# A two-layer hybrid diffusion step: other plan for the work beside the attention

## The edit

- The 8 copies of the transposed attention output per layer that stand beside the attention are done by VectorE; the 4 in the tail stay on ScalarE.
- The small Fourier groups `fp` are placed between the large ones `fe` and `fo`, one after each of the first three, and the fourth after the first `cv`.
- `act_decay` runs in two parts at units 30 and 32 in place of one at unit 31; the rows `w0` and `w1` on VectorE move one unit up.
- In the plan, `HOLD["slab"]` is 2.0 instead of 0.6 and `HOLD["at"]` 1.2 instead of 1.6, so groups behind them may be given the other bank or another order.
- TensorE waits for the ABt tiles by name before the first `fp`, `fe` and `fo`.

```diff
-HOLD = {... "slab": 0.6, "at": 1.6, "tr": 1.9,
+HOLD = {... "slab": 2.0, "at": 1.2, "tr": 1.9,
...
         if n < 3:
             early += [("vo", (9 + n,), 0), ("vo", (9 + n,), 1)]
-    early += [("fp", (0, c), None) for c in range(2)]
+            early.append(("fp", (n // 2, n % 2), None))
     for nt in range(NT):
         early += [("cv", (0, nt), 0), ("cv", (0, nt), 1)]
-        if nt < 2:
-            early.append(("fp", (1, nt), None))
+        if nt == 0:
+            early.append(("fp", (1, 1), None))
...
-           22: "a1", ..., 28: "w0", 29: "w1", 30: "A1", ...}
+           22: "a1", ..., 27: "w0", 28: "w1", 30: "A1", ...}
-W_AT = 31
+W_AT = [30, 32]
...
+            if it.kind == "at":
+                put(dve, u if UNITS[u][1] == 0 else u + 1, ("at", it))
+                continue
...
-            sp.wait_ge(self.g_wi, l + 1)
+            sp.wait_ge(self.g_wi, 2 * (l + 1))
...
             c, p = it.args[0], 0 if it.kind == "fe" else 4
+            if c == 0 and half in (0, None):
+                self.pe_channels(pe, l, range(4 + p, 8 + p))
...
                 pe.wait_ge(self.d_dft, 16)
+                self.pe_channels(pe, l, range(4))
...
+    def pe_channels(self, pe, l, tiles):
+        for t in tiles:
+            ab = the(l, "ab", t)
+            pe.wait_ge(self.s_free[ab.bank], ab.n + 1)
...
-            if u == W_AT:
-                self.act_decay(act, l)
+            if u in W_AT:
+                self.act_decay(act, l, W_AT.index(u))
...
-    def act_decay(self, act, l):
-
+    def act_decay(self, act, l, d):
         act.wait_ge(self.g_w0, l + 1)
         v = self.t1[:].rearrange("p (t x) -> p t x", x=128)
-        for r, tiles in ((0, slice(1, 4, 2)), (32, slice(0, 3, 2))):
-            act.activation(out=v[r:r + 4, tiles, :], in_=v[r:r + 4, tiles, :], func=AF.Exp)
-            ins = act.activation(out=v[r:r + 4, 4:12, :], in_=v[r:r + 4, 4:12, :], func=AF.Exp)
-        ins.then_inc(self.g_wi, 1)
+        r, tiles = ((0, slice(1, 4, 2)), (32, slice(0, 3, 2)))[d]
+        act.activation(out=v[r:r + 4, tiles, :], in_=v[r:r + 4, tiles, :], func=AF.Exp)
+        act.activation(out=v[r:r + 4, 4:12, :], in_=v[r:r + 4, 4:12, :], func=AF.Exp).then_inc(self.g_wi, 1)
...
+        elif kind == "at":
+            tile = AITEMS[4 * it.args[0]]["q0"] // 128 + it.args[1]
+            dve.wait_ge(self.s_full[it.bank], it.n + 1)
+            dve.tensor_copy(out=self.attnT[:, :, tile * 128:(tile + 1) * 128],
+                            in_=bank[:].bitcast(BF16).rearrange("p (i c) -> p i c", c=128)[:, 0:4, :]).then_inc(
                 self.s_free[it.bank], 1)
```

More of the change, by code:

```diff
@@ L143 @@
 SLAB_SLOT = [1, 1, 1, 3, 4, 3, 4, 3, 4, 3]
-HOLD = {"ab": 1.6, "vo": 1.9, "fe": 1.6, "fo": 2.4, "fp": 1.3, "cv": 3.4, "gf": 1.6, "pf": 1.0, "slab": 0.6, "at": 1.6, "tr": 1.9,
+HOLD = {"ab": 1.6, "vo": 1.9, "fe": 1.6, "fo": 2.4, "fp": 1.3, "cv": 3.4, "gf": 1.6, "pf": 1.0, "slab": 2.0, "at": 1.2, "tr": 1.9,
         "kt": 2.0}
@@ L224 @@
 ROWS_AT = {8: "min", 9: "logf", 10: "sum0", 11: "sum1", 12: "sum2", 14: "a", 15: "max0", 16: "max1", 19: "max2", 21: "negm",
-           22: "a1", 23: "a2", 24: "a3", 25: "a4", 28: "w0", 29: "w1", 30: "A1", 32: "A2", 33: "A3", 34: "A4"}
+           22: "a1", 23: "a2", 24: "a3", 25: "a4", 27: "w0", 28: "w1", 30: "A1", 32: "A2", 33: "A3", 34: "A4"}
 TR_AT = 23
-W_AT = 31
+W_AT = [30, 32]
 P_SIDE, A_SIDE, A_TAIL, M_SIDE = [], [], [], []
@@ L2029, in dve_side @@
             dve.scalar_tensor_tensor(out=buf[:], in0=buf[:], scalar=1.0, in1=bank[:], op0=ALU.add, op1=ALU.mult).then_inc(
+                self.s_free[it.bank], 1)
+        elif kind == "at":
[3 more added lines that the diff above has]
+                            in_=bank[:].bitcast(BF16).rearrange("p (i c) -> p i c", c=128)[:, 0:4, :]).then_inc(
                 self.s_free[it.bank], 1)
```

## The program it belongs to

```python
z = h @ w_in
qa, ka, va, qm, km, vm, om, gm, fu, bg = split(z)
attn = _attend(qa, keys, vals)                     # A) 8 query heads, 4 key/value heads
qk = silu(_short_conv(concat([qm, km]), conv_w))   # B) mLSTM inputs
hm = sigmoid(om) * rmsnorm(_mlstm_bidir(...))
fo = fft2(fu, axes=(positions, channels)).real     # C) Fourier mixing
g_a, g_m, g_f = split(sigmoid(bg), 3)
merged = g_a * (attn @ w_pa) + g_m * (hm @ w_pm) + g_f * (fo @ w_pf)
x = x + gate1 * (merged @ w_out)
```

## The kernel as it stood

| | before |
|---|---|
| three timed executions | 1813.95, 1816.66, 2036.06 us |
| median | 1816.66 us |
| profiled execution: its own time | 1814.87 us |
| its span on the slowest core (others 1806.6 and up) | 1813.3 us |
| PE busy | 1659.1 us (91%) |
| ACT busy | 732.7 us (40%) |
| DVE busy | 692.1 us (38%) |
| chain that ended last, PE's share | 79% |

### One profiled run, no edit

The page is one execution under the profiler, slowest core; times in us unless marked ns, Lnnn a source line. Parts: engine busy times, 40 slices in busy tenths (PEclk is TensorE's granted clock), DMA queues, the critical chain, the costliest instruction groups (busy, mean ns, idle before and its releaser), DMA issues.

```text
span 1813.3 us, 29627 instructions; the slowest of 8 cores (1806.6 to 1813.3 us)
## 1 busy us (share of the span) xinstructions
PE 1659.1 (91%) x10584; PEld 781.1 (43%) x10584; DVE 692.1 (38%) x1121; ACT 732.7 (40%) x1176; POOL 414.6 (23%) x443
## 2 busy tenths in 40 slices
PE   5687888989999999999998788898989999999999
PEld 4333434444444444444443343334444444444454
DVE  2573742345535221221228465334553532111111
ACT  4557756633426311111325687664342631111111
POOL 1381100036560011111016500003656102000100
PEclk8798999999999999999999899999999999999999
DMA  9936594892566189779171324158146529451812
GB/s 229 148 126 93 78 138 82 147 232 40 65 168 75 18 117 127 101 97 88 47 136 42 55 43 60 47 115 219 40 55 184 62 32 102 52 58 17 97 49 58
DMA packets 196957, 169.59 MB, mean 94 GB/s; under 512 B 57984, under 2 KB 184320, under 8 KB 194256
## 3 DMA queue, kind: packets, MB, share of 16 engines
q0 software_dynamic: 153072, 95.59, 42.3%
q1 hardware_dynamic: 43744, 72.11, 12.6%
HBM read 229.08 MB, written 34.19 MB: 145 GB/s over the span
## 4 chain that ended last, share of the span: by engine, by line
PE 79%; DVE 6%; issue 5%; ACT 4%; POOL 3%; DMA 2%; another core or an unknown queue 0%; SPq 0%; DVEq 0%; ACTq 0%; POOLq 0%
PE bank L1422 25%; PE bank L1450 13%; PE bank L1104 9%; PE bank L1395 4%; PE bank L1364 4%; PE bank L1119 3%; PE bank L1181 3%; PE bank L1195 3%; PE bank L1135 3%; PE bank L1127 3%; PE bank L1356 1%; PE bank L982 1%; DMA xtmp<-xin 1%; PE bank L988 1%; PE bank L1155 1%
## 5 line engine op out<-in xcount | busy, mean ns | idle before, releaser
L1422 PE MATMUL bank<-hT,wb 128*128 128x512 bf16 x2112 | 462.3, 381 | 6.6 <-DVE hid L2287 6.6
L1422 PEld LDWEIGHTS bank<-hT,wb 128*128 128x128 bf16 x2112 | 206.7, 98 | 257.5 <-issue 14.0
L1450 PE MATMUL bank<-hid,f2w 128*128 128x512 bf16 x1056 | 235.4, 379 | 1.0 <-DVE modT L1887 1.0
L2287 DVE TENSOR_TENSOR hid<-bank,fsl 128x512 bf16<-128x512 f32 x132 | 91.1, 691 | 365.9 <-ACT fsl L1827 365.9
L1827 ACT ACTIVATE fsl<-bank 128x512 bf16<-128x512 f32 x132 | 78.6, 597 | 373.0 <-PE bank L1422 372.2
L1608 ACT ACTIVATE PT<-bank 128x1024 bf16<-128x1024 f32 x176 | 180.1, 1024 | 84.0 <-PE bank L1181 83.2
L1104 PE MATMUL bank<-hT,wb 128*128 128x512 bf16 x768 | 191.0, 386 | 20.8 <-DVE gab L2029 6.1
L1450 PEld LDWEIGHTS bank<-hid,f2w 128*128 128x128 bf16 x1056 | 103.3, 98 | 120.4 <-issue 1.0
L1503 ACT ACTIVATE nsq<-xT 128x512 bf16<-128x512 f32 x96 | 59.2, 627 | 142.7 <-DVE xT L2298 90.8
L1104 PEld LDWEIGHTS bank<-hT,wb 128*128 128x128 bf16 x768 | 69.9, 99 | 102.4 <-issue 31.5
L2298 DVE SCALAR_TENSOR_TENSOR xT<-bank,modT,xT 128x512 f32<-128x512 f32 x48 | 36.0, 751 | 196.5 <-PE bank L1450 196.5
(11 more groups left out here) (208 smaller groups left out, 2118.8 us busy)
## 6 DMA issues: line engine op xcount, KB each, us to landing
wb<-w_f POOLq DMA_DIRECT2D x44, 512.0 KB, 10.5
wb<-w_in POOLq DMA_DIRECT2D x20, 1024.0 KB, 14.0
wb<-w_ada POOLq DMA_DIRECT2D x20, 1024.0 KB, 16.4
xs<-xT SPq DMA_DIRECT2D x6, 2048.0 KB, 6.8
fsc<-gfb SPq DMA_DIRECT2D x48, 256.0 KB, 3.6
part<-fsc SPq DMA_DIRECT2D x8, 1536.0 KB, 12.3
xT<-xs SPq DMA_DIRECT2D x6, 2048.0 KB, 16.6
f2w<-w_f POOLq DMA_DIRECT2D x16, 704.0 KB, 18.4
```

The lines of the kernel that those rows point to most:

```text
L1422: mm = pe.matmul(banks[(2 * i + gv) % 6][:], lhsT=wv[:, k, c0:c0 + 128], rhs=self.hT[:, nt, k, :], start=(k == 0), stop=(k == 7))
L1450: mm = pe.matmul(banks[FBANK[g % 5]][:], lhsT=self.f2w[j][:, k, :], rhs=self.hid[:, k, nt * 512:(nt + 1) * 512], start=(k == 0), stop=(k = ...
L2287: dve.tensor_tensor(out=self.hid[:, j, nt * 512:(nt + 1) * 512], in0=self.banks[(2 * i + 1) % 6][:], in1=self.fsl[i % 2][:], op=ALU.mult). ...
```

## Measured

New time over old: 1.0043, so close to no change.

The changed kernel takes 1824.28 us (median of 6 runs, 1820.87 to 1828.32); the kernel before, on the same chip, 1815.81 us. The ratio is 1.0043, with a 95% interval of 1.0031 to 1.0056: the change made the kernel slower by 0.43%.

A forecast was written before the change was run, and what follows sets the result against it. TensorE was taken to bound both attention stretches, with its waits for banks 6 and 7 to win. Gains of 4.8, 4 and 3 us made 11.8, less 4 for new waits and clock: 8 us, so 1809 us, range 1799 to 1818.

The forecast's parts named there:

- moving the copies to VectorE shortens ScalarE's queue: Copies of attnT beside the attention: a 1.6 us TensorE wait and a few like it per layer shrink, 4 us over both layers.
- strongest rival: VectorE's copies wait for transposes, delaying divisions and taps; new bank order adds waits; 10 us per layer, 1837 us; no separate chance.
- the granted clock as given: TensorE's clock in the layer 0 attention: granted at 0.94, it gives no more than it gives now.
- new waits: Both attentions: in the reshuffled plan other groups meet busy banks; with the granted clock, 4 us taken back from the gain.
- The Fourier order and the split exponents: Small Fourier groups spaced out and decay exponents in two parts: nearly all of a 2.7 us bank wait goes, 4.8 us over both layers.
- The slab hold: Layer 0 attention: a longer planned slab hold sends the next group to the other bank, winning 3 of 5.2 us of waits.

## Looking back

### Why the prediction was wrong

**What was forecast, and the main cause of the outcome.** The forecast was 1809 us (1799 to 1818), a gain of 8 us; the changed kernel took 1824.28 us, a loss of 0.43% (7.8 us). The main cause is the move of the copies of the transposed attention output to VectorE, and in it the place in VectorE's queue of the four late ones of each layer, which stand beside the convolution taps. With every other part of the change kept and the copies on ScalarE the kernel took 1814.94 us (0.9979 of before); with nothing but the copies moved it took 1830.50 us (1.0065). With only the four late copies of each layer back on ScalarE it took 1817.67 us (0.9996). With all copies on VectorE but two of them ahead of the taps it took 1814.88 us (0.9966, interval 0.9928 to 1.0003).

**The step that failed: "moving the copies to VectorE shortens ScalarE's queue", a gain of 4 us.** It had the wrong sign; the copies cost 11.6 us, of which 8.5 us lie in the four late ones of each layer. The step looked at averages: VectorE was busy for 99 of 237 us and ScalarE for 153. What counted here is what stands in front of the copy at the moment when its transposes end. For the longest wait, the transposes end where the taps (1.60 us), a reciprocal (0.20) and a division (0.69) begin on VectorE; for the other long one the taps alone stand in front. TensorE's waits for a copy became 2.7 and 3.3 us in layer 0 and 2.3 and 3.3 us in layer 1, from 1.6 and 1.5 with ScalarE. The prediction named a delay on VectorE in its strongest rival, but as one that the copies bring to the divisions and taps, and with a worse order of banks. What happened was the reverse: the copy stood behind them, and the other order of banks cost nothing in sum.

**What the prediction left out: the clock behind a wait.** It took the granted clock as given. About half of what the copies cost is there. With nothing but the copies moved, the attention of layer 0 grew by 7.1 us, with 3.7 us more of low clock and 3.9 us more of idle time, and that of layer 1 by 4.8 us, with 2.1 and 2.6 us (means of four cores). In a stretch at half clock every matmul takes about double its time: eight that took 1.89 us took 3.46, in a stretch of 3.4 us. (Idle time and low clock overlap in part, so the two don't add up exactly.) In the ten attention units around the late copies, over eight cores and two layers, the kernel before had no such stretch, the changed kernel 30, and the kernel with the copies back on ScalarE none.

**Small Fourier groups, decay exponents, hold figures: a gain of 7.8 us, less 4 us for new waits.** The waits that were to go did go: that of 2.7 us for the bank behind the decay block in both layers, and the slab wait, from 5.3 us to below 1. Together, with the copies on ScalarE, these parts gained 0.21%, or 3.8 us, which is just 7.8 less 4. That is partly luck, as the terms themselves were off. The Fourier order and the split exponents were put at 4.8 us; alone they gained nothing that can be told from noise (0.9995 of before), though the waits for ScalarE's evictions into that group's tile fell by some 5 us in each layer. The slab hold was put at 3 us, and it gained about 3, from two ratios whose intervals overlap. Where the rest went is in the traces: waits for the gate weights that had not landed (2 to 3 us in layer 0), for ScalarE's evictions of the output gate and of the Fourier branch's first stage (1.8 us), and, with the longer slab hold, for the convolution banks (3.3 us in layer 0).

**The sum.** The 11.6 us are the difference of two ratios (1.0043 and 0.9979), so with the gain of 3.8 us they give the measured loss by construction. The check is the kernel with nothing but the copies moved: its loss of 11.8 us less the gain of 3.8 us makes 8.0 us, against 7.8 measured.

### What to carry to other kernels

Before a piece of work moves to a less busy engine, look in the timeline at what that engine does at the moment when the piece becomes ready; the copy of the attention output itself got shorter here (0.59 to 0.41 us on VectorE) and TensorE's wait for it more than doubled (1.53 to 3.31 us). If it must go there, put it ahead of the long work in that queue. And do not price a plan by its idle sum alone: in layer 1 the changed kernel had the same idle sum as the kernel before (28.5 and 28.4 us) and took 2.4 us longer, with 2.8 us more of low clock. Short waits are no guarantee either: in the kernel with two copies ahead of the taps, two waits of about 1 us close together had a low-clock stretch beside them in 13 of 16 cases.

### What the runs showed of the hardware

Stretches of low granted clock begin beside single waits of TensorE of 2 to 3 us. In the attentions of six traces (the kernels before and after, and the four that have part of the change; eight cores, from 20 us behind the start of each), 97 of 168 waits of 2 us or more had the start of a low-clock stretch beside them (from 0.5 us before TensorE resumed to 3.5 us behind), against 60 of 587 waits of 1 to 2 us and 48 of 1471 of 0.2 to 1 us. In the kernel with two copies ahead of the taps 30 of 98 waits of 1 to 2 us had one, so length alone does not tell. That a wait brings the low clock is a coincidence counted, not a separate experiment; but of the 30 stretches beside the late copies all 14 behind the wait of 3.3 us were gone when it had been cut to 0.7 us, and with every copy on ScalarE none of the 30 was left (with the late ones alone there, four were). They fall differently from core to core with the same program, and the cores' spans differ too: 1809.4 to 1821.1 us in the changed kernel, whose time is that of the slowest core. The Trainium skill, "TensorE: Matmul & The Clock Gate", section "A second HAM failure mode: psum-queue depth-cycling", tells of TensorE idling briefly between groups of matmuls that cycle through PSUM banks, often enough that the clock swings between its two levels. The traces here agree as far as they go: in the traces before and after the granted clock was only ever at 1.2 or 2.4 GHz, and no fall stands in the units of the late copies in the kernel before, 30 in the changed one, where the waits for a bank are long.
